# Output block first in a step, and VectorE's recurrence ahead of its convolution, in a four-layer hybrid decoder on eight cores

## What was changed

In the parts h > 0, and in the steps c > 0 of these, the two groups of the output block stand ahead of the projections xr and gr in TensorE's order, not behind them. In the same steps VectorE runs `residual` of this block and `chain` of the step before ahead of the convolution; before, they came behind it, in even parts residual first, in odd parts chain first. Part 0 and all steps c = 0 keep their order.

```diff
@@ half_order
     for c in range(NCH):
-        out += [("xr", c, t) for t in T] + [("gr", c, t) for t in T]
         i = block_at(h, c)
-        if i is not None:
-            out += [("o", i, 0), ("o", i, 1)]
+        block = [] if i is None else [("o", i, 0), ("o", i, 1)]
+        head = [("xr", c, t) for t in T] + [("gr", c, t) for t in T]
+
+        out += head + block if h == 0 or c == 0 else block + head
         out += [("cc", c, t) for t in T]
@@ prog_dve
                 for c in range(NCH):
                     s = 8 * h + c
                     CW = W if odd else XPAD - 3
+                    if h > 0 and c > 0:
+                        residual(h, block_at(h, c))
+                        chain(h, c - 1)
                     e.wait_ge(a_xr, s + 1)
                     e.wait_ge(a_xc, s + 1)
                     e.wait_ge(g_h4, s + 1)
@@
                     ins.then_inc(d_cv, 1)
-                    if not odd:
+                    if c == 0:
                         residual(h, block_at(h, c))
-                    if c > 0:
+                    if h == 0 and c > 0:
                         chain(h, c - 1)
-                    if odd:
-                        residual(h, block_at(h, c))
```

## The computation

```python
z = x @ w_in + b_in
xr, gr, cb, cc, ch, gc, g_rnn, g_conv = jnp.split(z, SPLITS, axis=-1)
xr_c, c4_new = _causal_dwconv(c4_buf, xr, conv4_w)       # width 4
xr_c = xr_c + conv4_b
hs, hT = _rglru(xr_c, h0, reset, w_rg_a, b_rg_a, w_rg_x, b_rg_x, rg_lambda)
        # r, i = sigmoid of two block-diagonal products of xr_c; a = exp(-8 r softplus(-lam))
        # h_t = a_t h_(t-1) + sqrt(1 - a_t^2) i_t xr_c_t
y_rnn = (hs * jax.nn.silu(gr)) @ w_rnn_out
v, c3_new = _causal_dwconv(c3_buf, cc * ch, conv3_w)     # width 3
y_conv = (cb * v * jax.nn.silu(gc)) @ w_conv_out
m = jax.nn.sigmoid(g_rnn) * y_rnn + jax.nn.sigmoid(g_conv) * y_conv
x = _layernorm(ALPHA * x + m @ w_out, ln_g, ln_b)
```

## The kernel as it stood

| | before |
|---|---|
| median of 3 runs | 2708.82 us (2708.18 to 2900.45) |
| profiled execution, its own time | 2707.74 us |
| its span, slowest core | 2706.2 us (cores: 2703.8 to 2706.2) |
| mean granted TensorE clock | 0.997 to 0.998 |
| PE busy | 2662.0 us, 98% |
| VectorE busy | 1668.0 us, 62% |
| ScalarE busy | 1363.0 us, 50% |
| GpSimd busy | 1100.1 us, 41% |

### Profiler output for the unedited kernel

How to read it: one execution, slowest core, us unless ns; L and a number is a source line. 1 busy time by engine, 2 the same in 40 slices (tenths; PEclk the granted TensorE clock), 3 DMA queues, 4 the chain that set the end, 5 groups by cost and what they waited for, 6 DMA issues and landing times.

```text
span 2706.2 us, 41530 instructions; the slowest of 8 cores (2703.8 to 2706.2 us)
## 1 busy us (share of the span) xinstructions
PE 2662.0 (98%) x14208; PEld 1386.2 (51%) x14208; DVE 1668.0 (62%) x1485; ACT 1363.0 (50%) x1657; POOL 1100.1 (41%) x1239
## 2 busy tenths in 40 slices
PE   7999999999999999999999999999999999999997
PEld 3444455565444455556544445555654444555564
DVE  4773378833788238873388824876348872577626
ACT  4662276721667236761277614676136751476513
POOL 2220056610465306651056621755006651366403
PEclk9999999999999999999999999999999999999999
DMA  8846335582467945567346692565725669154642
GB/s 164 134 70 107 60 69 104 103 145 48 77 111 119 173 76 87 100 116 129 54 86 107 117 182 49 96 117 100 131 39 95 121 118 179 32 108 81 118 100 86
DMA packets 125627, 277.87 MB, mean 103 GB/s; under 512 B 61808, under 2 KB 61808, under 8 KB 124912
## 3 DMA queue, kind: packets, MB, share of 16 engines
q0 software_dynamic: 50112, 182.74, 44.2%
q1 hardware_dynamic: 75312, 92.47, 12.2%
HBM read 407.19 MB, written 37.32 MB: 164 GB/s over the span
## 4 chain that ended last, share of the span: by engine, by line
PE 90%; issue 4%; DVE 3%; ACT 1%; DMA 1%; POOL 0%; DVEq 0%; POOLq 0%; ACTq 0%
PE ps L338 80%; PE ps L364 8%; PE ps L351 1%; DVE ub L691 1%; DVE xc L662 1%; DMA xb_a<-xch 1%; DVE tx L640 0%; ACT xr L464 0%; ACT xc L488 0%; DVE ub L698 0%; DVE xblk L612 0%; POOL xcb L938 0%; DVE sout L695 0%; ACT L539 0%; ACT av L539 0%
## 5 line engine op out<-in xcount | busy, mean ns | idle before, releaser
L338 PE MATMUL ps<-xb_b,wring 128*128 128x384 bf16 x6144 | 1018.9, 326 | 0.0
L338 PE MATMUL ps<-xb_a,wring 128*128 128x512 bf16 x4096 | 908.7, 380 | 26.4 <-DMA wring<-wall 13.6
L338 PEld LDWEIGHTS ps<-xb_b,wring 128*128 128x128 bf16 x6144 | 599.4, 98 | 403.0 <-issue 5.0
L338 PEld LDWEIGHTS ps<-xb_a,wring 128*128 128x128 bf16 x4096 | 398.9, 98 | 518.2 <-issue 48.6
L662 DVE SCALAR_TENSOR_TENSOR xc<-xr,parT,xc 128x1072 f32<-128x1072 bf16 (+1 forms) x192 | 264.2, 1376 | 235.1 <-ACT xc L490 111.7
L827 POOL DMA_DIRECT2D wring<-wall x319 | 181.0, 576 | 537.1 <-PE ps L338 493.5
L338 PE MATMUL ps<-pb,wring 128*128 128x384 bf16 (+1 forms) x1280 | 246.1, 347 | 0.2
L338 PE MATMUL ps<-qb,wring 128*128 128x384 bf16 (+1 forms) x1280 | 246.1, 347 | 0.0
L364 PE MATMUL ps<-wo,mb 128*128 128x512 bf16 x1088 | 244.6, 379 | 0.0
L709 DVE SCALAR_TENSOR_TENSOR cc<-ub,parT,cc 128x1056 f32<-128x1056 bf16 (+1 forms) x128 | 218.1, 1704 | 14.0 <-DVE cc L705 0.9
L865 POOL TENSOR_SCALAR stat<-stat 128x1 f32<-128x1 f32 x68 | 19.0, 279 | 507.5 <-ACT xo L429 507.5
(11 more groups left out here) (132 smaller groups left out, 3065.9 us busy)
## 6 DMA issues: line engine op xcount, KB each, us to landing
wring<-wall POOLq DMA_DIRECT2D x319, 512.0 KB, 11.3
xres<-xblk SPq DMA_DIRECT2D x51, 512.0 KB, 3.6
xblk<-xres SPq DMA_DIRECT2D x47, 512.0 KB, 8.6
xblk<-xtok SPq DMA_DIRECT2D x17, 512.0 KB, 8.7
wo<-wout POOLq DMA_DIRECT2D x16, 512.0 KB, 22.5
y<-xblk SPq DMA_DIRECT2D x13, 512.0 KB, 3.5
gbt<-gb SPq DMA_DIRECT2D x4, 1024.0 KB, 39.3
xb_b<-xch POOLq DMA_DIRECT2D x3, 768.0 KB, 22.6
```

The source lines that it names most:

```text
L338: ins = e.matmul(ps[:, n % 8, 0:N], wring[:, un % NSLOT, half, k, :], src[:, t, k, :] if src is xb[h % 2] else src[:, k, t * N:(t + 1) * N ...
```

## Forecast, written ahead of the run

TensorE, busy for 98% of the span, was taken as the bound, so only its idle time could move. From 2709 us, some 8 us gained and 2 to 5 given back led to 2704 us, range 2693 to 2724.

## On the chip

The edit hardly moved the run time (-0.48%).

The changed kernel takes 2696.01 us against 2709.36 us before (medians of 7 runs each). The ratio is 0.9952 with a 95% interval of 0.9939 to 0.9965: about 13 us less, clear of the noise and well under the 2% that a verdict asks for. (Two of the 7 executions of each kernel took over 100 us longer, and the ratio leaves these out.)

The account below looks back on a forecast made before the run.

Parts of the forecast that it names:

- the late read of ch: Projection cb waits for ch's PSUM bank in parts 2, 4, 6; its end saves about 0.4 us in 21 steps, some 8 us.
- 0.4 us to spare: Before the change, GpSimd's cast ended at 806.83 and the gates began at 807.23, taken as 0.4 us of room.
- some 2 to 5 us given back: Cast for the gates ends between 807 and 808; a quarter of a microsecond in each of 21 steps is lost.
- The way to slower that I named: Cast keeps its 3.2 us behind convolution and statistics ending at 806; gates wait 2 us in 21 steps: 2750 us.
- the odd parts: Steps of odd parts show no wait for the bank of ch and stay as they are.

## Looking back

### Why the prediction was right, and what it mis-sized

The kernel was predicted at 2704 us (range 2693 to 2724) and measured at 2696, against 2709 before. Direction and place (the steps of parts 2, 4 and 6) were right. A net gain of 5 us was forecast, 8 gained and some 3 given back, and 13 came. The cause was taken for a wait, and it was a ring: a chain of work on several engines that leads from a buffer's release back to its next release.

**The main cause.** In parts 2, 4 and 6 the length of the step was set by a ring of ScalarE and VectorE. It leads from the gate sigmoids over exp, square, sqrt, the reading of xr and xc, the convolution, the adding of the block and the recurrence to its last product, which frees the buffer of the next sigmoids. In the trace before it takes 25.66 us without a pause, where TensorE needs 25.04. The change takes the recurrence out from behind the convolution, so the way from sqrt to the last product no longer leads over xr, xc and the convolution. 0.61 us in 21 steps are 12.8 us; the parts' steps fell by 12.26, and the span by 12.3. Three runs show it. With the recurrence ahead of the convolution and TensorE's order as before, the kernel took 2694.7 us against 2708.5. With every order as before and only ScalarE's square cut from 1024 to 8 columns, 0.85 us less in the ring, steps fell to 25.04 us as well, though VectorE's and GpSimd's slow operations stayed slow; cores at a full clock took 2690 to 2693 us against 2704 to 2706. And with the recurrence first and a second square of 1.15 us added, steps stayed at 25.03 to 25.25 us.

**Right, as a symptom: the late read of ch.** The prediction said that TensorE waits for a PSUM bank, as VectorE reads ch behind the recurrence, at 0.4 us in each of 21 steps, some 8 us. That gap was 0.44 us on average, and it went. That the price came out so near is partly luck: the 8.3 us of waits that it was read from hold seven waits (2.9 us) of part 0, which the change leaves alone, and only 5.4 us lay in the changed steps. The recurrence's last product (3.38 us beside GpSimd's affine, the scale and shift of the last block; 1.23 us without it) made the ring longer. With the affine moved behind the read of ch and nothing else changed, this wait was gone, and still steps fell only to about 25.35 us and the total not at all (2706.7 us against 2708.5). A second ring of 25.4 us, over the cast and TensorE's gates back to ScalarE, then held TensorE 0.33 us a step, and 5.4 us of new waits came at the ends of the parts. The Trainium skill, in "SBUF — State Buffer", section "SBUF: two separate sides", says that VectorE and GpSimd share one pair of ports under an exclusive lock: a VectorE instruction with two SBUF inputs and a GpSimd instruction that reads SBUF block each other, and the one that comes second waits until the other is done. The trace agrees: the product, which has two SBUF inputs, began at 806.84 and ended at 810.22, and the affine's first half, begun at 806.80, ended at 809.14, some 1.1 us before.

**The step that failed: "0.4 us to spare" for the cast.** The prediction took the time from the end of GpSimd's cast (806.83) to the start of the gates on TensorE (807.23) as room. It was the hand-over, which took 0.24 to 0.40 us in the 21 steps, and TensorE already stood idle in it: 7.22 us from the start of the projection cc to the gates, where it is 6.91 undisturbed, 0.20 us on average over the steps. So some 4 us of gain were missing from the sum. The list of waits doesn't name this gap. The distance from step to step, 25.65 against 25.04, would have held both.

**Wrong: some 2 to 5 us given back.** The prediction expected the cast to end 0.2 to 1.2 us later. The convolution did come later, as it said: before, it ended 6.05 us ahead of the gates (801.18 to 807.23), after, 2.51 us (802.24 to 804.75). And the slow part of the cast did shrink, as it said, but from 2.29 to 0.30 us, as the scan no longer ran beside it. Six of the 21 steps were longer than 25.04 us by 0.05 to 0.26, 0.9 us together. The way to slower that I named, 2750 us by a cast at its old price, didn't come.

**Right: the odd parts.** All steps of an odd part together took 246.0 to 246.4 us in both kernels.

**Not asked: which half does it.** TensorE's new order alone made the span 425 us longer, because the block's banks were then read only behind convolution and recurrence: up to 10.1 us of standstill in an odd step. With the recurrence first and TensorE's order as before, the steps took 1 us less in all than with the whole change (2694.7 us against 2696.0). So the block in front is the part of the change that brings nothing.

### What to carry to other kernels

When a step is longer than its busiest engine needs, look for a ring among the other engines: follow one from a buffer's release round to its next release, and compare its length with the step. Work that belongs to the step before and stands in the ring can go ahead of what this step waits for. Cures for single waits only led to the next ring here: with the cast made ahead of the statistics the kernel took 2715.4 us, with the affine later 2706.7, against 2708.5.

### What the runs showed of the hardware

- From the end of GpSimd's cast to the start of the matmul that waited for it passed 0.24 to 0.40 us in the kernel before and 0.24 to 0.41 with the affine later, in most steps 0.25. In the kernel after it was 0.25 us even in steps in which TensorE lost nothing. So a producer that ends 0.25 us ahead of its consumer is just in time, and 0.4 us ahead is little or no room.
- The cast of 128x128 on GpSimd took 2.29 us beside VectorE's scan, 1.29 us beside another VectorE product (cast first, in the step shown) and 0.30 us where VectorE ran neither. GpSimd's busy time fell from 1100.1 to 933.4 us with the same 1239 instructions.
- Standing still cost TensorE more than the time itself. With TensorE's new order alone, the 48 matmuls behind a pause of 10.07 us took 10.28 us, and 7.96 in the same kernel with no pause ahead. The windows of 10 us around that pause (columns: busy time and count of PE, PEld, DVE, ACT, POOL, then granted clock, DMA share, GB/s):

```profile
1150.00:1160.00 10.00, 10.00 (x58) 5.48 (x56) 4.82 (x5) 6.21 (x6) 1.18 (x1) 1.00 0.97 138
1160.00:1170.00 10.00, 2.93 (x19) 1.57 (x16) 7.89 (x5) 5.25 (x7) 6.70 (x5) 0.88 0.52 96
1170.00:1180.00 10.00, 7.00 (x29) 3.57 (x30) 2.75 (x4) 1.43 (x3) 2.74 (x3) 0.61 0.00 0
1180.00:1190.00 10.00, 10.00 (x64) 5.94 (x62) 6.07 (x5) 5.34 (x10) 6.91 (x7) 1.00 0.23 60
```

The pause is from 1162.93 to 1173.00. In windows of 2 us the granted clock is 1.00 up to 1166, 0.88 from 1166 to 1168, 0.50 from there to 1176, 0.56 to 1178 and 1.00 again behind it. So it fell from 2.4 to 1.2 GHz while TensorE stood idle, and the first matmuls behind the pause ran at 1.2 GHz. This adds 2.3 us to this pause. Behind the other pauses of 9.7 to 10.1 us in odd parts, where the profile shows the 48 matmuls as one row, they took 9.35 to 10.87 us, 1.4 to 2.9 more than 7.96.
